# Weighing the modulation on VectorE, Hyena's filter inside the feed-forward, and a rearranged front of layer 1 in an eight-core backbone kernel

## The chip, the cores and the metric

One Trainium2 chip, eight cores, one launch; each core computes 1,024 tokens with its own copy of all weights. The metric is device time in microseconds (us) of the slowest core; lower is better.

## What is computed

Two trunk layers over feature-major activations (1,024 features, 1,024 tokens a core). What bears on the change:

```python
def adaln(cond, w_mod, b_mod):                 # per layer: six rows of 1,024
    m = jax.nn.silu(cond) @ w_mod + b_mod
    return jnp.split(m, 6, axis=-1)
# layer 0: norm, modulate, projection, gated conv | RG-LRU, out projection, dense SwiGLU
# layer 1: norm, modulate, projection, latent attention | Hyena, out projection, experts
def hyena_filter(...):                         # depends on weights only, not on tokens
    hid = jnp.sin(z @ w1 + b1); hid = jnp.sin(hid @ w2 + b2)
    hf = hid @ w3                              # times decay; divided by its sum of magnitudes
y_d = x0 * long_conv(x1 * vv, kfilt, hy_bias)  # here: products with DFT tables Fk, Fz, iF
```

A vector of shift, scale and gate is needed in turn by norm, out projection and feed-forward of each layer, so each of the twelve groups of 1,024 columns of the two `w_mod` has a due place in the program.

## The kernel before

The program is written by hand for five instruction streams (TensorE, ScalarE, VectorE, GpSimd, SyncE) with semaphores: `at` waits for an event, `sig` announces it, `fence` waits for the end of a stage on the engines named. Each stream is in order, so the text of the program is its schedule; there is no planner. The stages on TensorE: sums of squares and `adaln(0, 0, 4)`; the gated convolution's projections (L501) with VectorE's work between them; the RG-LRU, eight turns; `adaln(0, 4, 10)`; `out_proj(0)` (L521), evicted on VectorE with the gate (L1324); norm 1 and `adaln` for ten more loads; two feed-forward units of 11 steps (four projections of eight matmuls each, L501) and 16 down products of 11 matmuls (L560); norm 2; the latent projections of layer 1 and two small norms (L673); the Hyena projections and short convolutions of 12 channel chunks (ScalarE L1136, L1141, L1146, VectorE L1513 to L1524); `adaln(1, 6, 12)`; eight transposed blocks (L697); the filter (L706, L716, L721); the products with `Fk`, `Fz` (L736) and `iF` (L752); then values, attention, the second out projection, router and experts, which the change leaves alone (a bank less in the out projection aside).

**Weights** go through a ring of six buffers of 1 MB in the order of the list `LOADS`; a load waits until the buffer's last use six entries earlier. GpSimd issues them (L1799, cast from float32 to bf16 on the way, queue q0), SyncE issues the tables `Fk`, `Fz`, `iF` (L1981, bf16 already, queue q1). `w_mod` is 24 entries of the ring: `adaln` (L481) waits for each and does 32 matmuls with one moving column. Queue q0 also carries `casts` (L1818): 36 pieces of expert weights, some 1.4 MB each, written back to memory as bf16 between other loads; pieces 0 to 4 beside the RG-LRU, 5 to 8 in the feed-forward, 8 to 21 behind it, 22 to 35 when the Hyena products end. SyncE loads the input, 19 small constants, and in order: the context tensors after the fence of norm 2, the stores of the caches, the first tables, the filter's constants after the short convolutions, tables, the decay (eight pieces, two buffers), the remaining tables.

Between the latent part and the convolutions all engines wait for fence `p1`, which includes SyncE's receipt of the store of `ckvn` (L2017, L2020), because GpSimd clears `Uh` (L1894) over its memory. In the convolutions ScalarE copies chunk k (L1146) only after VectorE finished it, and only then drains chunk k+1.

## Time and profile before

| | |
|---|---|
| time, median of 3 runs | 1899.07 us (1896.27 to 1899.96) |
| the profiled execution | 1906.91 us; span of its slowest core (4) 1905.9 us |
| spans of the eight cores | 1865.6 to 1905.9 us, granted clock 0.857 to 0.869 |
| TensorE, VectorE, ScalarE, GpSimd busy | 72%, 32%, 33%, 14% of the span |
| queue q0 / q1 | 206.87 MB, 68.5% of 16 engines' time / 51.51 MB, 9.8% |

Busy shares are averages over the whole span. The profile's rows give starts from the span's beginning; "idle" in brackets is what the engine waited just before, and who ended it.

### The profile page before, as it was taken

The numbers are of one execution on the slowest core, as the hardware profiler recorded it, in microseconds if no ns is written. First come the engines' busy times: TensorE is split into PE (matmuls) and PEld (weight loads), VectorE is DVE, ScalarE is ACT, GpSimd is POOL, SyncE is SP. The second block draws the span as 40 slices with busy tenths as digits, with TensorE's granted clock in tenths as the row PEclk, the third lists the DMA queues.
The fourth block names the chain that finished last, engine by engine and source line by source line (L and its number), as shares of the span: only waits on it lengthen the run. The fifth ranks groups of instructions, "written<-read, shape, count | busy, mean of one in ns | idle before, by whom it ended". The sixth has DMA issues, their size and how long they took to land.

```text
span 1905.9 us, 18976 instructions; the slowest of 8 cores (1865.6 to 1905.9 us)
## 1 busy us (share of the span) xinstructions
PE 1381.4 (72%) x6804; PEld 631.0 (33%) x6921; DVE 617.6 (32%) x780; ACT 637.9 (33%) x861; POOL 265.7 (14%) x287
## 2 busy tenths in 40 slices
PE   2669881859999866423597899979363989989980
PEld 0223331324444222121243344434031444444440
DVE  0435993221222312502353155442120211112216
ACT  2306882141011434421220555540461222222212
POOL 1022333010000101100003000001013111111103
PEclk9879995969999878755598899999586999999995
DMA  9969958999986899999345999929906175987418
GB/s 182 131 87 134 109 63 107 147 135 129 122 94 64 93 130 130 116 158 133 102 133 76 115 110 108 114 37 152 154 2 170 50 272 176 341 288 279 185 56 264
DMA packets 147916, 259.60 MB, mean 136 GB/s; under 512 B 20867, under 2 KB 100867, under 8 KB 145008
## 3 DMA queue, kind: packets, MB, share of 16 engines
q0 software_dynamic: 121200, 206.87, 68.5%
q1 hardware_dynamic: 26624, 51.51, 9.8%
q8 instruction: 58, 0.95, 0.2%
q14 instruction: 34, 0.28, 0.1%
HBM read 491.35 MB, written 79.72 MB: 300 GB/s over the span
## 4 chain that ended last, share of the span: by engine, by line
PE 56%; DMA 16%; issue 11%; DVE 6%; ACT 6%; SPq 4%; POOL 2%; DVEq 0%; ACTq 0%; POOLq 0%
PE ps L501 13%; PE ps L930 10%; PE ps L521 5%; PE ps L942 4%; PE ps L560 4%; DMA wt<-exw_up,ix 4%; SPq L1981 3%; PE ps L736 3%; PE ps L602 3%; DMA ring<-l_w_mod 2%; PE ps L817 2%; PE ps L815 2%; PE ps L828 2%; PE ps L830 2%; DMA ring<-l_w_in 2%
## 5 line engine op out<-in xcount | busy, mean ns | idle before, releaser
L501 PE MATMUL ps<-h,ring 128*128 128x512 bf16 (+1 forms) x1422 | 343.6, 399 | 69.2 <-DVE ymix L1386 18.5
L930 PE MATMUL ps<-wt,hT 128*128 128x512 bf16 (+1 forms) x1081 | 234.1, 368 | 16.1 <-DMA wt<-exw_up,ix 13.5
L501 PEld LDWEIGHTS ps<-h,ring 128*128 128x128 bf16 (+1 forms) x1456 | 146.9, 102 | 266.8 <-issue 116.9
L930 PEld LDWEIGHTS ps<-wt,hT 128*128 128x128 bf16 x1104 | 107.2, 99 | 122.2 <-issue 24.1
L1752 DVE TENSOR_TENSOR aexp<-sgm,ps 128x512 bf16<-128x512 f32 (+1 forms) x69 | 44.4, 644 | 284.4 <-PE ps L930 223.9
L1215 ACT ACTIVATE pT<-ps 128x1024 bf16<-128x1024 f32 x96 | 98.2, 1024 | 83.5 <-PE ps L817 83.5
L942 PE MATMUL ps<-wt,aT 128*128 128x512 bf16 x490 | 110.8, 379 | 1.7 <-ACT aT L1246 0.8
L977 ACT ACTIVATE sq<-x 128x512 bf16<-128x512 f32 x64 | 34.7, 616 | 219.2 <-PE ps L489 85.8
L1263 ACT ACTIVATE sgm<-ps 128x512 f32<-128x512 f32 (+1 forms) x69 | 38.8, 562 | 196.7 <-PE ps L930 189.4
L521 PE MATMUL ps<-ymix,ring 128*128 128x512 bf16 x376 | 86.2, 390 | 15.3 <-DVE ymix L1622 9.4
L481 PE MATMUL ps<-siluc,ring 128*128 128x1 bf16 x768 | 22.1, 165 | 101.9 <-DMA ring<-l_w_mod 79.5
L489 PE MATMUL ps<-sq,ones_bf 128*128 128x512 bf16 x62 | 30.1, 538 | 73.5 <-ACT sq L977 41.3
L1012 ACT ACTIVATE sgt<-ps 128x512 f32<-128x512 f32 x44 | 26.2, 597 | 159.7 <-PE ps L501 159.7
L560 PE MATMUL ps<-actt,ring 128*128 128x512 bf16 x345 | 75.9, 379 | 0.4
L817 PE MATMUL ps<-qr,kr_all 128*128 128x512 bf16 x192 | 74.2, 387 | 2.3 <-ACT kn L1199 1.2
L815 PE MATMUL ps<-qn,kn 128*128 128x512 bf16 x185 | 71.3, 385 | 2.9 <-DVE at L1610 1.4
L1337 DVE TENSOR_TENSOR actt<-sgt,ps 128x512 bf16<-128x512 f32 x44 | 30.3, 688 | 131.4 <-PE ps L501 131.4
L942 PEld LDWEIGHTS ps<-wt,aT 128*128 128x128 bf16 x506 | 49.5, 98 | 58.1 <-issue 1.0
L1317 DVE TENSOR_TENSOR nt<-x,rstd 128x512 f32<-128x512 f32 x64 | 43.1, 691 | 75.1 <-ACT rstd L982 49.1
L602 PE MATMUL ps<-U,dg 128*128 128x512 f32 x128 | 60.3, 625 | 4.5 <-ACT av L1057 2.9
L828 PE MATMUL ps<-pT,v 128*128 128x512 bf16 x187 | 56.4, 381 | 6.8 <-DVE obs L1618 4.5
L521 PEld LDWEIGHTS ps<-ymix,ring 128*128 128x128 bf16 x384 | 38.4, 100 | 62.7 <-issue 20.1
(276 smaller groups left out, 1861.7 us busy)
## 6 DMA issues: line engine op xcount, KB each, us to landing
ring<-l_w_mod POOLq DMA_DIRECT2D x24, 1024.0 KB, 32.2
exw_gate<-l_exp_gate POOLq DMA_DIRECT2D x12, 1408.0 KB, 67.7
exw_up<-l_exp_up POOLq DMA_DIRECT2D x12, 1408.0 KB, 89.0
yrows<-ysb SPq DMA_DIRECT2D x23, 512.0 KB, 3.0
ring<-l_w_in POOLq DMA_DIRECT2D x11, 1024.0 KB, 13.5
exw_down<-l_exp_down POOLq DMA_DIRECT2D x6, 1536.0 KB, 82.3
exw_down<-l_exp_down POOLq DMA_DIRECT2D x6, 1280.0 KB, 65.0
ring<-l_w_out POOLq DMA_DIRECT2D x8, 768.0 KB, 25.1
```

Of the source, the lines that this page charges most:

```text
L501: i = mm(out[0:M, :], v[:, kc, col:col + M], H(kc, hh), start=(kc == 0), stop=(kc == 7))
L521: i = mm(PS[u % 8][:], v[:, kc, o2 * 128:(o2 + 1) * 128], ym[kc][:, HS[hh]], start=(kc == 0), stop=(kc == 11))
L560: i = mm(PS[u % 8][:], v[:, kc, o2 * 128:(o2 + 1) * 128], actt0[kc][:, HS[hh]], start=(kc == 0), stop=(kc == 10))
L602: i = mm(PS[7 * j % 4 * 2 + hh], dg[j % 2][:, k, :], U4[:, k + hh * 512:k + (hh + 1) * 512], start=(k == 0), stop=(k == 3))
L736: i = mm(PS[(f % 2) * 4 + 2 * w + part][:], fv[:, c, col:col + 128], SD(part, c) if w == 0 else ZTM(c), start=(c == 0), stop=(c == 7))
L815: mm(PS[2 * pair + hh], kn[hd_ % 2][:, kt * 128:(kt + 1) * 128], qn[hd_ % 2][:, HS[hh]], start=True, stop=False)
L817: i = mm(PS[2 * pair + hh], kr_all[:, kt * 128:(kt + 1) * 128], qr[hd_ % 2][:, HS[hh]], start=False, stop=True)
L828: mm(PS[4 + hh], vt[kt][:, hd_ * 128:(hd_ + 1) * 128], p_[:, HS[hh]], start=(kt == 0), stop=(kt == NKT - 1))
L930: i = mm(PS[v % 2 * 2 + k][:, 0:w], hT[s % 2][:, kc * 128:(kc + 1) * 128], ex(s, (EXG, EXU)[k] + (kc * 1408 + c0) * 2, w), start=(kc == 0) ...
L942: i = mm(PS[6 + hh], aT[s % 2][:, kc * 128:(kc + 1) * 128], ex(s, EXD + (kc * 1024 + hh * 512) * 2, 512), start=(kc == 0), stop=(kc == 10))
L1215: av_(out=pT[k % 4][:], in_=P2[(kt + max(0, min(4, (kt - 1) // 2))) % 2], func=AF.Exp, scale=SC).then_inc(*sig("pT", (hd_, kt)))
L1981: d(out=rtile(name, k, n), in_=src).then_inc(*sig(rsem(name), name, by=16))
```

## The change

The modulation: `w_mod` leaves the ring. SyncE loads it as float32 in 48 pieces of 1 MB (`mod_weights`, 4 KB rows, three buffers `wsb`); VectorE scales each row block by its element of silu(c) and adds up (`weigh`, two instructions over 1,024 columns each); when eight blocks are in, `mod_sums` adds over partitions with eight float32 matmuls against a column of ones. The pieces are spread: 0 to 7 ahead of norm 0, 8 to 11 in the gated convolution, 12 to 19 in `out_proj(0)`, 20 to 47 in the feed-forward. The filter is computed in steps of the feed-forward, whose projections use banks 0 to 4 of PSUM instead of all eight; its tiles lie in memory of their own there and `rS` among the constants. In layer 1's front the context copies come late, squares are taken from PSUM, the two roots are 1,024 wide, gains are applied on VectorE, VectorE clears only `Uh`'s edges, fence `p1` no longer includes SyncE, and the convolutions' copy of chunk k follows the drain of chunk k+1. `casts` 5 to 8 move behind the feed-forward.

```diff
+MODBANK = (2, 2, 7, 7, 7, 5, 5, 5, 5, 5, 5, 5)
+MODCOL = (0, 8, 16, 24, 32, 48, 0, 8, 16, 24, 32, 40)
...
-        def adaln(L, g0, g1, bank):
...
-                pe.wait_ge(*at(rsem(("wm%d" % L, g)), ("wm%d" % L, g)))
-                v = rtile(("wm%d" % L, g), 8, 512)
-                for oc in range(4):
-                    col = g * 4 + oc
-                    for kc in range(8):
-                        i = mm(PS[bank][:, col:col + 1], v[:, kc, oc * 128:(oc + 1) * 128], siluc[:, kc:kc + 1],
-                               start=(kc == 0), stop=(kc == 7))
-                i.then_inc(*sig("modmm", (L, g), ("rfree", ("wm%d" % L, g))))
+        def mod_sums(g):
+
+            pe.wait_ge(*at("wgh", (g, 7)))
+            for c in range(8):
+                col = MODCOL[g] + c
+                i = mm(PS[MODBANK[g]][:, col:col + 1], wac[g % 2][:, c * 128:(c + 1) * 128], one1[:], start=True, stop=True)
+            i.then_inc(*sig("modmm", g))
...
+                if n == 1 and hh == 1:
+                    mod_sums(4)
...
+                        if L == 0 and u == 12:
+                            mod_sums(3)
...
+        def filter_step(un, jj):
+
+            if un == 0 and jj in (1, 6):
+                li = jj // 6
+                pe.wait_ge(*at("fcst", "all"))
+                if li:
+                    pe.wait_ge(*at("hid", 0))
+                for hh in range(2):
+                    mm(PS[6 + hh][0:64, :], (fw1, fw2)[li][0:(33, 64)[li], :], (zin, hid[0])[li][0:(33, 64)[li], HS[hh]],
+                       start=True, stop=True).then_inc(*sig("mlp", (li, hh)))
+            elif un and jj < 8:
+                pe.wait_ge(*at("hid", 1))
+                pe.wait_ge(*at("w3", 1))
+                for k in (2 * jj, 2 * jj + 1):
+                    if k >= 2:
+                        pe.wait_ge(*at("hft", k - 2))
+                    mm(PS[6 + k % 2][:], hid[1][:, jj * 128:(jj + 1) * 128], fws[:, k % 2 * 512:(k % 2 + 1) * 512],
+                       start=True, stop=True).then_inc(*sig("hf", k))
+            elif un and jj == 10:
+                pe.wait_ge(*at("hft", 15))
+                for j in range(4):
+                    for pc_ in range(8):
+                        pe.wait_ge(*at("hab", pc_))
+                        i = mm(PS[7][:, j:j + 1], hab[pc_][:, j * 128:(j + 1) * 128], ones_bf[:, 0:1], start=(pc_ == 0),
+                               stop=(pc_ == 7))
...
-                        free_ffn(u - 8)
+                        free_ffn(u - 5)
...
+                    filter_step(un, jj)
+                    if jj in ((5, 9), (3, 7, 10))[un]:
+                        mod_sums((5 + (jj - 5) // 4, 8 + (jj - 3) // 3)[un])
...
+                if g == 2:
+                    mod_sums((7, 11)[un])
...
         pe.wait_ge(*at("th", (7, 3)))
-        adaln(0, 4, 10, 0)
-        pe.wait_ge(*at("mod", (0, 16)))
+        mod_sums(2)
...
-        adaln(0, 10, 12, 4)
-        adaln(1, 0, 6, 5)
         pe.wait_ge(*at("lnv", (1, 1)))
-        pe.wait_ge(*at("mod", (1, 0)))
+        pe.wait_ge(*at("mod", (0, 24)))
...
+                pe.wait_ge(*at("cqr", (3 + s, hh)))
...
-                    mm(PS[2 * s + hh][:], ones_bf[:], sqs[(6 * s + n * hh + c) % 3][:], start=(c == 0),
+                    mm(PS[(6, 0)[s] + hh][:], ones_bf[:], sqs[2 * (3 * s + c) + hh], start=(c == 0),
...
-        pe.wait_ge(*at("rst", (1, 1, 0)))
+        pe.wait_ge(*at("rst", (1, 0)))
+        pe.wait_ge(*at("rt2", 1))
...
-        adaln(1, 6, 12, 7)
         for tc in range(8):
-            if tc == 7:
-                pe.wait_ge(*at("mod", (1, 24)))
...
-        pe.wait_ge(*at("fcst", "all"))
-        for li in range(2):
...
                     act.wait_ge(*at("fgu", (un, jj, hh)))
-                    av_(out=sgt0[k % 3][:], in_=PS[(60 * un + 4 * jj + hh) % 8][:], func=AF.Silu).then_inc(
+                    av_(out=sgt0[k % 3][:], in_=PS[(60 * un + 4 * jj + hh) % 5][:], func=AF.Silu).then_inc(
                         *sig("sg", (un, jj, hh), ("end", ("ff%d" % un, "act"))))
+                filter_step(un, jj)
...
-        act.wait_ge(*at("ctx", "all"))
-        for c in range(2):
...
-        for s, n, nf, gain in ((0, 3, 384, qn_g), (1, 2, 256, kvn_g)):
-            src = cq if s == 0 else ckr
...
-        fence(act, "p1", ("pe", "act", "dve", "sp"))
+                av_(out=dst[0:M, HS[hh]], in_=PS[(2 * k + hh) % 8][0:M, :], func=AF.Copy).then_inc(*sig("cqa", (k, hh)))
+                if k < 5:
+                    av_(out=sqs[2 * k + hh], in_=PS[(2 * k + hh) % 8], func=AF.Square).then_inc(
+                        *sig("sqs", (k // 3, hh, k % 3), ("cqr", (k, hh))))
+        for s, n, nf in ((0, 3, 384), (1, 2, 256)):
+            act.wait_ge(*at("sss", (s, 1, n - 1)))
+            av_(out=rsts[s][:], in_=P2[(3, 0)[s]], func=AF.Ln, bias=EPS, scale=1.0 / nf).then_inc(*sig("rst", (s, 0)))
+            act.wait_ge(*at("rst", (s, 0)))
+            av_(out=rsts[s][:], in_=rsts[s][:], func=AF.Exp, scale=-0.5).then_inc(*sig("rst", (s, 1)))
+        act.wait_ge(*at("ctx", "all"))
+        act.wait_ge(*at("krz", 0))
+        for c in range(2):
+            av_(out=ckva[c][:, 0:LCTX], in_=ctxf[:, c, :], func=AF.Copy).then_inc(*sig("ctxc", c))
+        av_(out=kr_all[0:64, 0:LCTX], in_=ctxk[:], func=AF.Copy).then_inc(*sig("ctxc", 2))
+        for c in range(2):
+            act.wait_ge(*at("ckvn", c))
+            av_(out=ckva[c][:, LCTX:LK], in_=ckvn[:, c, :], func=AF.Copy).then_inc(
+                *sig("ckva", c, ("end", ("p1", "act"))))
...
+        fence(act, "p1", ("pe", "act", "dve"))
...
+            if k < 4 or k % 2 == 0:
+                act.wait_ge(*at("cvs", (k, 4)))
+                dst = ym[8 + k] if k < 4 else zf[(k - 4) // 2]
+                av_(out=dst[:], in_=cvh[k % 2][:], func=AF.Copy).then_inc(*sig("uca", k, ("uc", k)))
...
-            if k < 4 or k % 2 == 0:
-                act.wait_ge(*at("cvs", (k, 4)))
...
+            if k:
+                conv_copy(k - 1)
...
-        act.wait_ge(*at("fcst", "all"))
...
+        fence(act, "p1", ("sp",))
...
+        def weigh(n):
+
+            g, q = divmod(n, 4)
+            a_, w = wac[g % 2], wsb[n % 3]
+            dve.wait_ge(*at("ws%d" % (n % 3), n))
+            for i in range(2):
+                kc = 2 * q + i
+                if kc == 0:
+                    if g >= 2:
+                        dve.wait_ge(*at("modmm", g - 2))
+                    ts(out=a_[:], in0=w[:, 0, :], scalar1=siluc[:, 0:1], scalar2=None, op0=ALU.mult).then_inc(
+                        *sig("wgh", (g, 0)))
+                else:
+                    dve.wait_ge(*at("wgh", (g, kc - 1)))
+                    stt(out=a_[:], in0=w[:, i, :], scalar=siluc[:, kc:kc + 1], op0=ALU.mult, in1=a_[:],
+                        op1=ALU.add).then_inc(*sig("wgh", (g, kc)))
...
+                if L == 0:
+                    weigh(12 + oc)
...
+            if un == 0 and jj in (2, 3, 4):
+                filter_sin(0, 2 * jj - 4, 2 * jj - 2)
+            elif un == 0 and jj in (7, 8, 9):
+                filter_sin(1, 2 * jj - 14, 2 * jj - 12)
+            elif un:
+                if jj < 8:
+                    filter_taps(jj)
+                if 2 <= jj <= 9:
+                    filter_absmax(jj - 2)
...
+                weigh(20 + 14 * un + jj)
+                filter_step(un, jj)
+                if un == 0 and jj == 6:
+                    modulation(0, 40, 48, 5)
...
+                if oc < 3:
+                    weigh(31 + 14 * un + oc)
...
+        for n in range(8):
+            weigh(n)
...
+            weigh(8 + j)
...
-        modulation(0, 16, 40, 0)
+        modulation(0, 16, 24, 2)
         out_proj(0)
         fence(dve, "inB", ("pe", "act", "dve", "pool", "sp"))
+        modulation(0, 24, 40, 4)
         norm(1)
-        modulation(0, 40, 48, 4)
-        modulation(1, 0, 24, 5)
...
+        dve.wait_ge(*at("sabs", 3))
+        v.reciprocal(out=rS[:], in_=PS[7][:, 0:4]).then_inc(*sig("rS", 0))
+        modulation(1, 0, 48, 11)
...
+        dve.wait_ge(*at("rst", (0, 1)))
+        for c in range(3):
+            stt(out=cqn[c][:], in0=cq[c][:], scalar=qn_g[:, c:c + 1], op0=ALU.mult, in1=rsts[0][:], op1=ALU.mult).then_inc(
+                *sig("cqn", c))
+        dve.wait_ge(*at("rst", (1, 1)))
+        for c in range(2):
+            stt(out=ckvn[:, c, :], in0=ckr[c][:], scalar=kvn_g[:, c:c + 1], op0=ALU.mult, in1=rsts[1][:],
+                op1=ALU.mult).then_inc(*sig("ckvn", c))
...
+            v.memset(Uh[i][:, 0:T + 2:T + 1], 0.0).then_inc(*sig("uhz", i, ("end", ("p1", "dve"))))
+        fence(dve, "p1", ("act", "dve"))
...
-        dve.wait_ge(*at("fcst", "all"))
...
+        fence(dve, "p1", ("sp",))
...
-            casts(5 + 2 * un, 7 + un)
...
-        modw(0, 0, 4)
...
-        modw(0, 4, 5)
...
-            if j in (2, 3, 6):
-                modw(0, *{2: (5, 6), 3: (6, 7), 6: (7, 9)}[j])
-        modw(0, 9, 10)
         for q in range(4):
             load(("wo0", q), wview(W["l0_w_out"], 0, 12, q * 256, 256), 12, 256)
-        modw(0, 10, 12)
-        modw(1, 0, 6)
...
-        casts(8, 13)
-        modw(1, 6, 8)
+        casts(5, 12)
         fence(pool, "n2", ("act", "dve"))
         g.memset(kr_all[64:128, :], 0.0).then_inc(*sig("krz", 0))
-        fence(pool, "p1", ("pe", "act", "dve", "sp"))
-        for i in range(2):
-            g.memset(Uh[i][:], 0.0).then_inc(*sig("uhz", i))
-        casts(13, 17)
-        modw(1, 8, 12)
+        fence(pool, "p1", ("pe", "act", "dve"))
+        casts(12, 17)
         casts(17, 22)
...
+        def mod_weights(n0, n1):
+
+            for n in range(n0, n1):
+                g, q = divmod(n, 4)
+                if n >= 3:
+                    sp.wait_ge(*at("wgh", ((n - 3) // 4, (n - 3) % 4 * 2 + 1)))
+                d(out=wsb[n % 3][:], in_=wview(W["l%d_w_mod" % (g // 6)], q * 256, 2, g % 6 * 1024, 1024)).then_inc(
+                    *sig("ws%d" % (n % 3), n, by=16))
+
         for c in range(8):
-            d(out=x[:, c, :], in_=xv[:, c, :]).then_inc(*sig("xin", c, ("xin", "all"), by=16))
+            d(out=x[:, c, :], in_=xv[:, c, :]).then_inc(*sig("xin%d" % c, 0, by=16))
+            if c in (1, 3, 5):
+                mod_weights(c // 2, c // 2 + 1)
...
+        mod_weights(3, 12)
         sp.wait_ge(*at("u4z", 0))
         d(out=Hs, in_=zero_d).then_inc(*sig("hz", 0, by=16))
...
-        fence(sp, "n2", ("act", "dve"))
+
+        fence(sp, "inB", ("pe", "act", "dve", "pool"))
+        mod_weights(12, 20)
+        sp.wait_ge(*at("op", (0, 7, 1)))
+        for i, (t, src) in enumerate([(zin, zin_d), (fw1, W["l1_hy_f_w1"]), (fw2, W["l1_hy_f_w2"]),
+                                      (fw3, W["l1_hy_f_w3"]), (fb1, W["l1_hy_f_b1"]), (fb2, W["l1_hy_f_b2"])]):
+            d(out=t[:], in_=src).then_inc(*sig("fcst", i, ("fcst", "all"), by=16))
+        dv = decay_d.rearrange("(c p) n -> p c n", p=128)
+        for c in range(8):
+            if c == 2:
+                mod_weights(20, 36)
+            if c >= 2:
+                mod_weights(34 + c, 35 + c)
+                sp.wait_ge(*at("hft", 2 * (c - 2) + 1))
+            d(out=dec[c % 2][:], in_=dv[:, c, :]).then_inc(*sig("dec%d" % (c % 2), c, by=16))
+        mod_weights(42, 48)
+        fence(sp, "ff1", ("pe", "act", "dve"))
+        d(out=rcos[:], in_=ropecos_d).then_inc(*sig("rope", 0, by=16))
...
         d(out=ctxf[:], in_=ctx_ckv_d.rearrange("(c p) t -> p c t", p=128)).then_inc(*sig("ctx", 0, by=16))
         d(out=ctxk[:], in_=ctx_kr_d).then_inc(*sig("ctx", "all", by=16))
...
-        sp.wait_ge(*at("ckvn", (1, 1)))
+        sp.wait_ge(*at("ckvn", 1))
         d(out=ckv_out_d.rearrange("(c p) t -> p c t", p=128), in_=ckvn[:]).then_inc(*sig("kro", 1, by=16))
+        tables(0, 1)
         sp.wait_ge(*at("kro", 1))
         sp.wait_ge(*at("krm", "all"))
         sp.h.nop().then_inc(*sig("spe", 1, ("end", ("p1", "sp"))))
-        tables(0, 1)
-        fence(sp, "p2", ("pe", "act", "dve"))
-        for i, (t, src) in enumerate([(zin, zin_d), (fw1, W["l1_hy_f_w1"]), (fw2, W["l1_hy_f_w2"]),
-                                      (fw3, W["l1_hy_f_w3"]), (fb1, W["l1_hy_f_b1"]), (fb2, W["l1_hy_f_b2"])]):
-            d(out=t[:], in_=src).then_inc(*sig("fcst", i, ("fcst", "all"), by=16))
-        tables(1, 3)
-        dv = decay_d.rearrange("(c p) n -> p c n", p=128)
-        for c in range(8):
-            if c >= 2:
-                sp.wait_ge(*at("hft", 2 * (c - 2) + 1))
-            d(out=dec[c % 2][:], in_=dv[:, c, :]).then_inc(*sig("dec%d" % (c % 2), c, by=16))
-        tables(3, 4)
+        tables(1, 4)
```

## Rows read from the trace of the kernel before

**Rows 1.** The page's chain that ended last, by engine.
```profile
PE 56%; DMA 16%; issue 11%; DVE 6%; ACT 6%; SPq 4%; POOL 2%; DVEq 0%; ACTq 0%; POOLq 0%
```
**Rows 2.** Windows: PE, PEld, DVE, ACT, POOL busy (instructions), clock, DMA share, GB/s.
```profile
311.00:330.00 19.00, 1.99 (x64) 2.01 (x66) 1.04 (x4) 0.00 (x0) 5.87 (x7) 0.50 1.19 148
530.00:645.00 115.00, 113.73 (x519) 51.63 (x528) 27.74 (x39) 13.13 (x22) 10.42 (x12) 1.00 0.68 76
...
945.00:1031.00 86.00, 84.16 (x376) 37.88 (x384) 41.22 (x64) 13.70 (x20) 2.12 (x3) 0.98 0.41 92
...
645.00:908.00 263.00, 122.05 (x568) 49.87 (x574) 73.32 (x102) 99.95 (x147) 19.89 (x24) 0.68 1.02 132
```
**Rows 3.** Timeline of the start: input, constants, modulation, first projections.
```profile
25.29 4.26 ACT L977 ACTIVATE sq<-x 128x512 bf16<-128x512 f32 x8 [20.19 <-DMA x<-xT]
47.47 0.23 DVE L1351 TENSOR_SCALAR nconva<-conva,flags 128x12 f32<-128x12 f32 x1 [45.42 <-DMA n<-l_norm]
...
70.51 7.07 PE L501 MATMUL ps<-h,ring 128*128 128x512 bf16 x31 [0.72 <-DMA ring<-l_w_in]
```
**Rows 4.** DMA queues in the window 8 to 33: packets, MB, share.
```profile
q0 software_dynamic: 2175, 2.20, 64.6%
q1 hardware_dynamic: 2136, 3.26, 44.8%
```
**Rows 5.** Groups of instructions with their mean ns.
```profile
L1513 DVE SCALAR_TENSOR_TENSOR cvh<-Uh,hsw,cvh 128x1024 f32<-128x1024 f32 x24 | 30.8, 1284 | 47.5 <-ACT cvh L1141 46.2
L1416 DVE TENSOR_SCALAR a<-a 128x1024 f32<-128x1024 f32 x16 | 10.9, 683 | 20.3 <-ACT a L1064 20.3
L1556 DVE TENSOR_TENSOR ymix<-ps,dec 128x512 bf16<-128x512 f32 x16 | 10.6, 686 | 37.2 <-DMA dec<-decay 32.7 <-PE ps L716 4.5
```
**Rows 6.** Timeline, out projection and the feed-forward's first units, with their waits.
```profile
311.06 4.04 POOL L1799 DMA_DIRECT2D ring<-l_w_out  x4
330.21 43.46 PE L521 MATMUL ps<-ymix,ring 128*128 128x512 bf16 x188 [5.36 <-DMA ring<-l_w_out]
387.21 11.38 ACT L995 ACTIVATE h<-nt,mod,gs 128x512 bf16<-128x512 f32 x16
419.68 5.56 PE L501 MATMUL ps<-h,ring 128*128 128x512 bf16 x25 [1.60 <-DMA ring<-l_ffn_up]
```
**Rows 7.** Timeline, float32 matmuls: LRU convolution, filter, and transposes.
```profile
139.01 7.11 PE L602 MATMUL ps<-U,dg 128*128 128x512 f32 x16 [1.59 <-DVE U L1395]
839.96 5.15 PE L697 MATMUL ps<-ident,zf 128*128 128x128 f32 x32
```
**Rows 8.** Timeline, layer 1's front: feed-forward's end to the short convolutions' end.
```profile
645.26 4.27 ACT L977 ACTIVATE sq<-x 128x512 bf16<-128x512 f32 x8 [41.70 <-DVE x L1342]
691.70 12.85 PE L501 MATMUL ps<-h,ring 128*128 128x512 bf16 x47 [9.49 <-ACT cq L1095]
741.96 1.85 POOL L1894 MEMSET Uh<- 128x1026 f32 x2 [38.02 <-SPq L2020]
816.73 1.23 DVE L1524 TENSOR_TENSOR zf<-cvh,zf 128x1024 f32<-128x1024 f32 x1
839.11 0.99 PE L481 MATMUL ps<-siluc,ring 128*128 128x1 bf16 x32 [10.21 <-DMA ring<-l_w_mod]
```
**Rows 9.** DMA queues, windows 780 to 813, 862 to 891 (two), 910 to 921, 731 to 741.
```profile
q0 software_dynamic: 2847, 4.03, 104.9%
...
q0 software_dynamic: 1013, 2.77, 82.9%
q1 hardware_dynamic: 1010, 0.96, 17.3%
...
q1 hardware_dynamic: 2050, 2.29, 69.4%
...
q1 hardware_dynamic: 272, 1.05, 30.6%
```
**Rows 10.** Timeline, the filter's wait for the decay and the first Hyena product.
```profile
921.21 1.29 DVE L1556 TENSOR_TENSOR ymix<-ps,dec 128x512 bf16<-128x512 f32 x2 [30.61 <-DMA dec<-decay]
945.35 4.89 PE L736 MATMUL ps<-ymix,ring 128*128 128x512 bf16 x14 [0.93 <-DVE rS L1569]
```

311 lines of the change are left out of this document (123 added, 188 removed).

## The prediction

> **What bounds the kernel now.** The chain that ended last [rows 1] is 56% TensorE and 16% DMA. So neither engine speed nor bandwidth alone decides; it has to be asked stage by stage which one ends last. The windows [rows 2] answer that. In the feed-forward TensorE is busy for 113.7 of 115 us, and DMA for 68%: TensorE bound. At 311 to 330 TensorE does 2 us of work in 19 while DMA is over 100%: it waits for `w_mod` and `w_out`. From 645, where the feed-forward ends, to 908 DMA runs at 102% and TensorE is busy for 122 of 263 us, and not until 945 does the first Hyena product start [rows 10]. The Hyena products then take 86 us at DMA 41%, TensorE bound again. The last 875 us aren't touched. I count times behind the feed-forward from its end, 645, as D = 0; the first Hyena product is then at D = 300 and its last at D = 386.
>
> **Part 1, the start: +26 us.** Before, the input (4.2 MB, q1) landed at 25.3, the constants at 47.4, and the third weight load let the projections go on at 70.5, four units in [rows 3]. Now q1 has 4.2 MB of input and three 1.05 MB pieces ahead of the constants and five pieces behind them, 12.6 MB, and q0 three loads. Rates: beside each other, q1 moved 3.26 MB in 25 us at 44.8%, so 291 GB/s of its own time, and q0 2.2 MB at 64.6%, 136 GB/s [rows 4]. Until 25.3 q1 moved some 190 GB/s of wall time. So the input and three pieces are in at about 41 (6.3 MB at 190 behind the 1 MB of the first 8 us). The constants took 22 us behind the input before; q0 is nearly done now, I take 13: 54. Five pieces at 291 GB/s are 18 us: 72. The last weighing, eight float32 sums (16 records, 0.16 us each at the transposes [rows 7], 5 us at half the clock), the additions and the paced sequence of h (0.71 us a chunk, 16 chunks: [rows 6] has 11.38 us for them) put the fifth projection unit at 97 instead of 70.5. Bounds: +15, if the constants cost 4 us and the sums 2; +35, if the constants keep their 22 us.
>
> The Trainium skill, DMA: Bandwidth & Descriptors (Anatomy of one DMA), fits a transfer at 2.0 us plus bytes at 436 GB/s. By it the 12.6 MB would take 29 us instead of the 43 of my rate, and this part would cost an estimated 12 us, not 26. The rows give 291, and the measurement stands in the sum.
>
> **Part 2, gated convolution and RG-LRU: 0.** Four weighings of 2.5 us (an instruction of 1,024 columns takes 1.284 us, the first of a group 0.683 [rows 5]) go behind VectorE's last work of a turn, where it idles some 7 us for the next projections. Without that cover: 10 us.
>
> **Part 3, out projection: 0 (-11 to +8).** The wait for modulation loads goes: `w_out` is issued at 311.06 [rows 6] with nothing ahead of it. But SyncE issues pieces 12 to 14 at the same moment. An engine seems to alternate between queues by packet: 4 KB pieces got 190 GB/s while 1 KB loads got 70 [rows 4]; `w_out` has packets of 512 B and gets less. Its first load lands at 320, the second waits behind pieces until 342, and the rest follows; 22 us of q0 and 29 us of q1 must pass in all. I let the stage end at 374, as before. Behind VectorE's eviction of each chunk stands a weighing; seven banks hide it (4.0 us of VectorE for 5.2 of TensorE).
>
> **Part 4, start of the feed-forward: -21.** Before, ten loads of `w_mod` stood ahead of the ring's first feed-forward weights, and the third unit started at 419.68 though h was complete at 398.6 [rows 6]. Now the weights follow `w_out` at once and are in by 378. Four units end at 402.6 instead of 423.2. What is late next is h itself.
>
> **Part 5, the feed-forward: +36.** It stays TensorE bound, so TensorE's additions count in full. Float32 matmuls: 16 records in 7.11 us are 0.444 a record and two records a matmul of 512 columns [rows 7]. The filter has 4 and 16 such: 20 x 0.89 = 18 us, and 32 short ones, 1: 19. Seven `mod_sums` of eight matmuls, 16 records at the transposes' 5.15/32 = 0.16: 2.6 us, rounded to 17 for seven. Bounds 26 and 46. VectorE has per step two products, a weighing and, in the second unit, two taps and a maximum: 1.4 + 2.5 + 1.9 = 5.8 us for TensorE's 7.0 to 8.8, so five banks suffice. DMA: 28 pieces at 3.6 us, 101, and 17.3 MB of ring loads at 136 GB/s, 127, and 9 for decay: 237 of 267 us. It fits, because pieces 5 to 8 of the casts are gone from here.
>
> **Part 6, from D = 0 to the last Hyena product: -72.** On the engines this is much more. ScalarE no longer waits for context tensors ahead of the drains (9.5 us), the store's receipt leaves the path (TensorE had begun on the convolutions before it; clearing waited 38 us for SyncE until 741.96), the copy one later makes VectorE the limit at some 46 us for twelve chunks instead of 76 (744 to 818), the wait for `w_mod` until 839.11 goes [rows 8], and so does the whole filter, with its 30.6 us wait for decay [rows 10]. I get the convolutions at D = 65, transposes done at D = 119, and with the tables there the end would be D = 210.
>
> But the tables aren't there. Behind the feed-forward stand 17 casts now, 24.4 MB, and a ring load: at 4.03 MB in 33 us, 122 GB/s [rows 9], 208 us; before, it was 14 casts and six `w_mod` loads, about as much. Beside casts, q1 got 0.96 MB in 29 us, 33 GB/s, while q0 kept 95 [rows 9]; with the casts gone it moved 208 GB/s. The first tables are issued at D = 63, behind the store of `ckvn`, 10 us [rows 9]. At 33 to 38 GB/s they land at D = 104, 134, 164, 195, 226, 255. The casts end at about 255 too, and the last two tables and `iF` follow at 5 us each. The products wait for each pair; the third pair starts at 255, the fourth ends at 284, `iF` takes 27.8: D = 312, with cold starts 314, for 386 before. Bounds: 285 (tables at 50 GB/s) and 335 (all at 33, a colder TensorE).
>
> **Sum.** 26 + 0 + 0 - 21 + 36 - 72 = -31; 1905.9 - 31 = 1875 for the span. The profiled execution took 1906.91, 7.8 over the median of 1899.07; in terms of that median I forecast 1868.
>
> **Rivals.** *Tables in time.* If q1 keeps a fair share beside the casts, the products end at D = 215 and the time is 100 us shorter, 1768. For it: the engines' own path supports it. Against: 33 GB/s in 29 us of direct evidence. Chance 0.1. By the skill's 436 GB/s (same section) the 24.4 MB of casts would be a matter of 56 us, and this rival would hold; 122 GB/s in the rows says otherwise.
>
> *Weighing starves, slower than before.* In each feed-forward step `weigh` stands ahead of VectorE's next product. If a piece takes longer than a step, 7.2 to 8.8 us, VectorE stalls with the banks full and TensorE behind it. The decisive rate is 146 GB/s (1.05 MB in 7.2 us). The store of `ckvn`, also long rows on q1, got 105 beside other load [rows 9], 10 us a piece; 22 steps would lose 2.1 us each, 46, and five chunks of the out projection 4.8 each, 24: 70 us in all, 1938. Against it: 190 GB/s beside ring loads of just this kind. Chance 0.15.
>
> *Costs eat the gain.* Start at +35, out projection +8, feed-forward +46, tables at the slow bound -51: +17; a mix of these leaves 1890 to 1905. Chance 0.12. That the waits for modulation merely move (sums late for `mod`) is in it: each group is weighed at least two steps ahead of its sum.
>
> **Numbers.** The forecast has 0.63; its own range is 1835 to 1895. A measurement here tells 0.2%, 4 us, from no change. Faster: 0.63 + 0.1 + 0.06; the same 0.04; slower 0.15 + 0.02. The range, 1800 to 1920, leaves out the tables-in-time case and the worse half of starving, under 0.2 together.
>
> **What would show it.** First projection with five units at 95 to 100, not 70. `wgh` pieces landing in under 6 us in the feed-forward, with TensorE above 97% busy for some 267 us. DMA above 100% for 250 us behind it, 33 to 40 GB/s for the tables, and TensorE waiting for `ring<-Fk` and `ring<-Fz` between pairs of products. The forecast is wrong if VectorE waits for `wsb` in the feed-forward, or if the products run through without gaps.

## The result and the profile after

The changed kernel took 1881.39 us (median of 21 runs) beside 1896.95 us for the kernel before; the ratio is 0.9918, 95% interval 0.9904 to 0.9932. In some runs the cores of one die show a lower granted clock and take some per cent longer; ratios leave these runs out, medians don't. The change makes the kernel faster by 0.8%, 15.6 us, half of the 31 that were forecast. The profiled execution took 1886.98 us, 5.6 over its median; that of before was 10.0 over the 21 runs' median.

The page after, its span, busy shares, queues and chain (columns as in the page of before):

```profile
span 1885.9 us, 18186 instructions; the slowest of 8 cores (1852.1 to 1885.9 us)
...
PE 1421.3 (75%) x6345; PEld 640.2 (34%) x6345; DVE 727.4 (39%) x874; ACT 626.9 (33%) x843; POOL 241.0 (13%) x261
...
q0 software_dynamic: 96240, 181.70, 55.8%
q1 hardware_dynamic: 39680, 101.84, 18.3%
...
PE 61%; issue 10%; DMA 9%; DVE 7%; another core or an unknown queue 5%; ACT 4%; SPq 3%; POOL 1%; DVEq 0%; ACTq 0%; POOLq 0%
```

Against [rows 1] DMA fell from 16% to 9% of the chain and TensorE rose from 56% to 61%. But the chain is that of core 1, and core 4 was the slowest before. The spans and granted clocks of three cores after (before: 1888.6, 1865.6 and 1905.9 us):

```profile
core 0: 1852.1 us, clock 0.873
core 1: 1885.9 us, clock 0.867
...
core 4: 1868.4 us, clock 0.877
```

Core 4 gained 37.5 us, core 1 lost 20.3, the mean of eight gained some 20.5. So the stages have to be compared on all cores. The table is worked out from the first or last start of one line in each stage, for core 4, on whose rows the forecast was built, and as the mean of the eight cores:

| change of each stage, us | forecast | core 4 | mean of 8 |
|---|---|---|---|
| to the last RG-LRU scan (before 305.0; mean 305.1) | +26 | +23.2 | +23.8 |
| from there to the feed-forward's end (339.4; 336.0) | +15 | +20.9 | +29.9 |
| from there (D = 0) to the last Hyena product (385.1; 381.1) | -72 | -72.9 | -68.7 |
| all behind it (876.4; 867.3) | 0 | -8.7 | -5.5 |
| sum | -31 | -37.5 | -20.5 |

But for a bank less in the second out projection the last stage holds no part of the change. In the six kernels of the experiments whose program is the same from the Hyena products on (`light_start`, `light_out`, `filter_bf16`, `old_copy`, `start_order`, `w_out_first`) it took 857.2 to 866.0 us on the mean of the cores, so one kernel's profile differs from another's by more than these 5.5 us, and they are not shown to be an effect.

**The start** on core 4, VectorE's timeline and then TensorE's (start, us, engine, line, operation, idle before):

```profile
56.50 2.67 DVE L1311 SCALAR_TENSOR_TENSOR wac<-wsb,siluc,wac 128x1024 f32<-128x1024 f32 x2 [15.73 <-DMA wsb<-l_w_mod]
...
64.71 8.24 DVE L1311 SCALAR_TENSOR_TENSOR wac<-wsb,siluc,wac 128x1024 f32<-128x1024 f32 x6 [0.45 <-DMA wsb<-l_w_mod]
```

```profile
73.10 3.54 PE L486 MATMUL ps<-one,wac 128*128 128x1 f32 x16 [10.23 <-DVE ident_bf L1439]
79.39 1.29 PE L507 MATMUL ps<-h,ring 128*128 128x512 bf16 x2 [2.75 <-ACT h L1005]
80.89 22.18 PE L507 MATMUL ps<-h,ring 128*128 128x512 bf16 x62 [0.21 <-ACT h L1005]
```

The constants arrive within the wait of 15.7 us, the last weighing ends at 73, the sums take 3.5, and the fifth of eight units of the projection starts halfway through the last row, at about 92. It was 70.5 [rows 3].

**The out projection** on core 4, TensorE:

```profile
345.55 13.04 PE L529 MATMUL ps<-ymix,ring 128*128 128x512 bf16 x48 [31.66 <-DMA ring<-l_w_out]
359.61 10.52 PE L529 MATMUL ps<-ymix,ring 128*128 128x512 bf16 x48 [1.02 <-DMA ring<-l_w_out]
371.01 10.52 PE L529 MATMUL ps<-ymix,ring 128*128 128x512 bf16 x48 [0.88 <-DMA ring<-l_w_out]
...
390.40 12.80 PE L529 MATMUL ps<-ymix,ring 128*128 128x512 bf16 x48 [7.20 <-DMA ring<-l_w_out]
```

Each quarter waits for its load; before, one row of 188 matmuls had a single wait of 5.36 [rows 6]. Counted from the last RG-LRU scan, the last of these matmuls ends 6.3 us later than before on core 4 (75.0 for 68.7) and 8.0 later on the mean of the cores (73.9 for 65.9).

**The feed-forward.** Windows of core 1 and core 4 (PE, PEld, DVE, ACT, POOL busy, clock, DMA share, GB/s), then TensorE's groups of core 4 from 440 to 690:

```profile
core 1: us, PE busy (x) PEld busy (x) DVE busy (x) ACT busy (x) POOL busy (x), PEclk, DMA share, GB/s
450.00:535.00 85.00, 85.00 (x328) 36.66 (x327) 44.83 (x51) 15.44 (x24) 5.15 (x5) 0.80 0.62 146
535.00:680.00 145.00, 145.00 (x646) 65.54 (x644) 75.28 (x95) 21.50 (x38) 9.94 (x11) 0.94 0.77 172
...
core 4: us, PE busy (x) PEld busy (x) DVE busy (x) ACT busy (x) POOL busy (x), PEclk, DMA share, GB/s
450.00:535.00 85.00, 85.00 (x407) 40.10 (x406) 58.43 (x66) 12.91 (x20) 7.73 (x8) 1.00 0.92 196
535.00:680.00 145.00, 145.00 (x699) 68.40 (x698) 75.89 (x96) 21.49 (x38) 10.87 (x11) 1.00 0.83 163
```

```profile
L507 PE MATMUL ps<-h,ring 128*128 128x512 bf16 x646 | 141.8, 379 | 0.0
...
L560 PE MATMUL ps<-fws,hid 64*128 64x512 f32 x32 | 15.8, 615 | 0.0
L486 PE MATMUL ps<-one,wac 128*128 128x1 f32 x112 | 13.2, 247 | 0.0
```

TensorE is busy all the time, on either core. But on core 1 the granted clock is 0.80 for 85 us and it does 328 matmuls where core 4, at 1.00, does 407; on core 0 it is 325 at 0.80. From the last scan to the end of the feed-forward these two took 382.7 and 391.5 us, the other six 354 to 361.

**Hyena** on core 4, whose feed-forward ends at 688.5, and the DMA queues from 870 to 900 (packets, MB, share of time):

```profile
802.77 3.61 PE L746 MATMUL ps<-ymix,ring 128*128 128x512 bf16 x16 [0.99 <-ACT h L1173]
822.84 6.42 PE L746 MATMUL ps<-h,ring 128*128 128x512 bf16 x16 [16.45 <-DMA ring<-Fz]
...
877.09 4.91 PE L746 MATMUL ps<-h,ring 128*128 128x512 bf16 x16 [19.63 <-DMA ring<-Fz]
...
929.11 6.19 PE L746 MATMUL ps<-h,ring 128*128 128x512 bf16 x16 [24.17 <-DMA ring<-Fz]
...
957.41 5.70 PE L746 MATMUL ps<-ymix,ring 128*128 128x512 bf16 x16 [15.20 <-DMA ring<-Fk]
...
973.31 27.79 PE L762 MATMUL ps<-ring,Ys 128*128 128x512 bf16 x128
1009.66 0.58 PE L776 MATMUL ps<-ring,ckva 128*128 128x512 bf16 x1 [8.56 <-DMA ring<-l_wv]
```

```profile
q0 software_dynamic: 1293, 2.81, 80.0%
q1 hardware_dynamic: 1291, 1.30, 20.5%
```

TensorE waits for six of the eight tables, all but the first `Fk` and the last `Fz`. The four `Fz` land at D = 134, 189, 241 and under 275, forecast were 134, 195, 255 and 265; the last product ends at D = 312.6. Queue q1 moves one packet for each of q0, and its packets are the 1 KB rows of the tables: 43 GB/s here, and 36 from 830 to 860 (1.08 MB in 30 us).

### The profile page after: what moved, and what is told of

Its sections match the earlier page's. It is cut to its first block, busy times and chain, and to the rows that moved or that the text cites. A ratio compares the mean times of both kernels' runs of the same rounds, so it can differ in the third digit from the quotient of the medians.

```text
span 1885.9 us, 18186 instructions; the slowest of 8 cores (1852.1 to 1885.9 us)
## 1 busy us (share of the span) xinstructions
PE 1421.3 (75%) x6345; PEld 640.2 (34%) x6345; DVE 727.4 (39%) x874; ACT 626.9 (33%) x843; POOL 241.0 (13%) x261
## 3 DMA queue, kind: packets, MB, share of 16 engines
q1 hardware_dynamic: 39680, 101.84, 18.3%
## 4 chain that ended last, share of the span: by engine, by line
PE 61%; issue 10%; DMA 9%; DVE 7%; another core or an unknown queue 5%; ACT 4%; SPq 3%; POOL 1%; DVEq 0%; ACTq 0%; POOLq 0%
PE ps L507 17%; PE ps L940 10%; PE ps L952 4%; PE ps L598 4%; PE ps L529 4%; DMA wt<-exw_up,ix 4%; PE ps L746 4%; PE ps L642 2%; DMA ring<-l_w_out 2%; PE ps L825 2%; PE ps L827 2%; PE ps L838 2%; SPq L2048 2%; PE ps L840 2%
## 5 line engine op out<-in xcount | busy, mean ns | idle before, releaser
L507 PE MATMUL ps<-h,ring 128*128 128x512 bf16 (+1 forms) x1456 | 369.6, 414 | 34.5 <-DVE ymix L1477 18.5
L940 PEld LDWEIGHTS ps<-wt,hT 128*128 128x128 bf16 x1104 | 106.5, 98 | 117.4 <-issue 18.3
L529 PE MATMUL ps<-ymix,ring 128*128 128x512 bf16 x384 | 94.8, 414 | 51.9 <-DMA ring<-l_w_out 42.4
L1218 ACT ACTIVATE pT<-ps 128x1024 bf16<-128x1024 f32 x96 | 98.4, 1024 | 85.8 <-PE ps L827 85.8
L1311 DVE SCALAR_TENSOR_TENSOR wac<-wsb,siluc,wac 128x1024 f32<-128x1024 f32 x84 | 107.6, 1281 | 42.8 <-DMA wsb<-l_w_mod 37.8
L598 PE MATMUL ps<-actt,ring 128*128 128x512 bf16 x352 | 79.9, 390 | 0.0
L746 PE MATMUL ps<-h,ring 128*128 128x512 bf16 x128 | 35.9, 444 | 56.5 <-DMA ring<-Fz 56.4
L825 PE MATMUL ps<-qn,kn 128*128 128x512 bf16 x192 | 73.9, 385 | 5.0 <-ACT pT L1218 2.0
L827 PE MATMUL ps<-qr,kr_all 128*128 128x512 bf16 x192 | 73.9, 385 | 0.0
L746 PE MATMUL ps<-ymix,ring 128*128 128x512 bf16 x128 | 35.6, 441 | 44.9 <-DMA ring<-Fk 43.9
```

Of the source, the lines that this page charges most:

```text
L507: i = mm(out[0:M, :], v[:, kc, col:col + M], H(kc, hh), start=(kc == 0), stop=(kc == 7))
L529: i = mm(PS[u % 7][:], v[:, kc, o2 * 128:(o2 + 1) * 128], ym[kc][:, HS[hh]], start=(kc == 0), stop=(kc == 11))
L598: i = mm(PS[u % 5][:], v[:, kc, o2 * 128:(o2 + 1) * 128], actt0[kc][:, HS[hh]], start=(kc == 0), stop=(kc == 10))
L746: i = mm(PS[(f % 2) * 4 + 2 * w + part][:], fv[:, c, col:col + 128], SD(part, c) if w == 0 else ZTM(c), start=(c == 0), stop=(c == 7))
L825: mm(PS[2 * pair + hh], kn[hd_ % 2][:, kt * 128:(kt + 1) * 128], qn[hd_ % 2][:, HS[hh]], start=True, stop=False)
L827: i = mm(PS[2 * pair + hh], kr_all[:, kt * 128:(kt + 1) * 128], qr[hd_ % 2][:, HS[hh]], start=False, stop=True)
```

## The experiments

The theory: behind the feed-forward the time hangs on the order in which bytes get through the DMA engines, which take a packet of each queue in turn, and no longer on the engines' work. The rivals: another limit of q1, engines slower than worked out, costs elsewhere that are absorbed. The time that a kernel gains over the changed one is the difference of two ratios, which is uncertain by 7 to 9 us. In the table the marks are means of eight cores of each profiled execution. "Scan" is the last RG-LRU scan, "FF" the time from it to the feed-forward's end, and the D columns give the first product with `Fk`, the last with `iF` and the attention's first matmul (L776).

| kernel | ratio to before, 95% | scan | FF | first | last | attention |
|---|---|---|---|---|---|---|
| before | 1 | 305.1 | 336.0 | 296.4 | 381.1 | 392.1 |
| changed kernel | 0.9918 (0.9904-0.9932) | 328.9 | 365.9 | 113.4 | 312.4 | 323.2 |
| long_rows | 0.9807 (0.9762-0.9853) | 328.3 | 357.9 | 113.3 | 243.0 | 308.7 |
| casts_in_ffn | none given | 329.8 | 366.3 | 113.9 | 275.4 | 286.5 |
| casts_late | 1.1160 (1.1094-1.1227) | 328.9 | 358.4 | 113.3 | 196.0 | 206.9 |
| light_start | 0.9795 (0.9756-0.9834) | 310.3 | 360.2 | 113.2 | 312.3 | 323.4 |
| light_out | 0.9858 (0.9824-0.9892) | 329.3 | 351.7 | 113.4 | 310.1 | 320.9 |
| filter_bf16 | 0.9845 (0.9810-0.9880) | 329.0 | 349.2 | 113.6 | 310.0 | 320.9 |
| old_copy | 0.9896 (0.9853-0.9939) | 330.1 | 359.1 | 141.4 | 309.2 | 320.0 |
| start_order | 0.9854 (0.9809-0.9899) | 322.6 | 359.0 | 113.2 | 313.0 | 323.9 |
| w_out_first | 0.9870 (0.9838-0.9902) | 328.6 | 352.4 | 113.2 | 312.5 | 323.5 |
| comb2 | 0.9349 (0.9316-0.9382) | 328.9 | 363.5 | 113.6 | 198.2 | 210.8 |
| comb3 | 0.9369 (0.9339-0.9399) | 323.1 | 374.4 | 113.8 | 199.6 | 215.3 |
| comb4 | 0.9320 (0.9284-0.9357) | 323.5 | 365.1 | 113.7 | 198.3 | 214.5 |

### Long rows for Fk and Fz

The two tables are laid out anew on the host, and the load reads them so:

```diff
-    load((nm, p), t.rearrange("(c p) n -> p c n", p=128)[:, :, p * 512:(p + 1) * 512], 8, 512)
+    load((nm, p), t[p * 128:(p + 1) * 128, :].rearrange("p (c n) -> p c n", c=8), 8, 512)
```

> The tables Fk and Fz are laid out on the host so that each partition's 8 KB of a load are one row; nothing else is changed. Theory: the DMA engines take one packet of each queue in turn. In the changed kernel q0 moved 1,079 packets (2.88 MB) and q1 1,079 (1.09 MB) in the same 30 us, so a 1 KB row travels beside 2.7 KB of cast. With rows of 4 KB or more a table (1.05 MB) should land in 6 to 12 us instead of 23 to 31, the last Hyena product should end at D = 215 to 240 instead of 312 (D counts from the end of the feed-forward), and then the attention's weights, which stand behind the casts, end last at about D = 250: 45 to 80 us off the time. Rival: the rate of q1 is set by something else than the size of its packets, such as the share that the casts leave in time; then the tables stay at 33 to 38 GB/s, the last product at D = 305 to 315, and the time moves by less than 5 us.

The queues on core 5 from 780 to 800, where `Fk` and `Fz` come, and from 860 to 890, where `iF` comes, and TensorE's waits:

```profile
q1 hardware_dynamic: 417, 3.06, 54.6%
q0 software_dynamic: 446, 1.01, 43.7%
...
q0 software_dynamic: 954, 2.60, 69.6%
q1 hardware_dynamic: 955, 1.91, 30.3%
```

```profile
878.32 1.86 PE L762 MATMUL ps<-ring,Ys 128*128 128x512 bf16 x4 [14.82 <-DMA ring<-iF]
...
1004.69 13.33 PE L776 MATMUL ps<-ring,ckva 128*128 128x512 bf16 x48 [66.49 <-DMA ring<-l_wv]
```

The theory holds at three sizes of row. Packets still come nearly one for one (417 and 446), and 3.06 MB in 417 packets are 7.3 KB each: the tables move at 153 GB/s where 1 KB rows got 43, and `iF`, whose rows are 2 KB, at 64. No product waits for `Fk` or `Fz` any more; the last product, held by `iF`, ends at D = 243 on the mean. The expected 45 to 80 us didn't come: 21 did. The attention's weights stand behind the casts and land at D = 309, not 250, because what q1 gets earlier, q0's casts get later (50 GB/s in the first window, where the changed kernel has 95). In the changed kernel these two waits, one behind the other, ended within 11 us of each other, so the attention starts only 14.5 us earlier.

The Trainium skill, DMA: Bandwidth & Descriptors (Queues, rings and completion order), says that each DMA engine goes round the queue rows it has work for, packet by packet. The equal counts in the windows above (1,293 and 1,291; 954 and 955) agree, and bytes over counts give 1.0 and 2.0 KB for a packet of q1 there, one row of its table.

### Three casts back in the feed-forward

```diff
                 load(("fu", un, b), wview(wu, 0, 8, c0 + c, n), 8, n)
+            casts(5 + 2 * un, 7 + un)
...
-        casts(5, 12)
+        casts(8, 12)
```

> Casts 5 to 7 are issued in the feed-forward again, as in the kernel before, instead of behind it. Theory: the end of the Hyena products is set by when the casts end and let the last tables through; three casts of 1.44 MB at 122 GB/s are 35 us, so the last product ends at D = 280 to 290 instead of 312, and the feed-forward, TensorE bound at 100%, stays as long (within 4 us): 20 to 30 us off the time. Rival: the modulation's pieces have filled the room in the feed-forward (DMA share 0.92 in its first half on cores 2 to 7), so it waits for its down weights or for the weighing and gets 15 to 35 us longer, and the time stays within 5 us or grows.

The last product comes 37 us earlier, about the three casts' length at 122 GB/s (35 us, [rows 9]), and so does the attention. Of that 8 us are given back in the feed-forward, which takes 358.5 us on the mean at full clock (`long_rows`, `casts_late` and `old_copy`) and 366.3 here: on five of eight cores TensorE waited 3.5 to 18.0 us for the down weights, which stand behind two casts on q0, as on core 1:

```profile
530.18 31.18 PE L598 MATMUL ps<-actt,ring 128*128 128x512 bf16 x132 [17.97 <-DMA ring<-l_ffn_down]
```

Only two of the seven runs count, 1849.49 and 1856.63 us, too few for an interval; the median of all seven was 1859.27, and that of the kernel before on the same chip 1900.14 us. Both stories had a part: the rival's wait exists, at a fifth of the gain.

### All seventeen casts behind the attention's weights

```diff
-        casts(5, 12)
...
-        casts(12, 17)
-        casts(17, 22)
...
-        casts(22, 36)
+        casts(5, 36)
```

> All 17 casts between the feed-forward and the Hyena products are issued behind the attention's four weight loads instead. Theory: without casts the tables land in 5 us each and the engines' own path ends the last Hyena product at D = 205 to 220, as forecast for tables in time. Then 31 casts of 1.44 MB at the 109 GB/s of the later stretch take about 410 us from D = 190, and layer 1's w_out, behind them on the queue, lands about 50 us later than now, so the time grows by 20 to 70 us. Rival: the front and the products themselves take longer than the 210 us worked out, and the last product ends at D over 260 even without casts.

Without casts the last product ends at D = 196.0, 116 us earlier: the engines' own path is even shorter than the 210 that I had worked out. The time grew by 11.6%, far over the 20 to 70 us expected, and not for `w_out`. Core 4, TensorE's and VectorE's waits (us in total, times, longest), and GpSimd's timeline:

```profile
DVE at L1661 <- DMA qr<-mk_r: 389.4, 1, 389.4
...
PE ps L799 <- DVE at L1662: 362.7, 1, 362.7
```

```profile
1255.94 1.47 POOL L1869 DMA_DIRECT2D exw_up<-l_exp_up  x2 [346.87 <-issue]
...
1259.10 1.85 POOL L1938 MEMSET qr<- 128x1024 bf16 x2
```

GpSimd issued 27 casts in 21 us and then stood for 347 us before it issued the 28th. What it waited for the trace doesn't say; queue q0 moved 37.4 MB at 110 GB/s meanwhile (910 to 1250 us). The clearing of `qr`, next on its stream, waited with it, the masks behind that, VectorE's rotation behind those, and with it the attention. Both theories missed this.

### Five pieces fewer at the start, five fewer in the out projection

`light_start` (pieces 3 to 7 not loaded) and `light_out` (pieces 15 to 19) have the same edit with other numbers:

```diff
+                if 3 <= n < 8:
+                    continue
...
-            dve.wait_ge(*at("ws%d" % (n % 3), n))
+            if not 3 <= n < 8:
+                dve.wait_ge(*at("ws%d" % (n % 3), n))
```

> Pieces 3 to 7 of the modulation's weights, 5.2 MB, aren't loaded; their weighings use pieces 0 to 2 again, so the modulation's first 16 columns are other numbers. Theory: the start is bound by the bytes of q1, 5.2 MB at 291 GB/s are 18 us; the fifth projection unit starts at 75 to 82 instead of 97, every later mark up to the end of the feed-forward moves by as much, and the time falls by 15 to 22 us. Rival: the start is bound by VectorE's eight weighings and the sums (20 and 5 us), or the delay is absorbed by a later wait for w_out or for the tables; then the unit moves by under 8 us, or the time by under 8 us although the unit moved.

The scan comes 18.6 us earlier, as 5.2 MB at 291 GB/s say [rows 4], FF stays that of full clock (360.2), D stays, and the time falls by 1.2% of before, 23 us. The start is paid in bytes of q1, and it is passed on in full.

> Pieces 15 to 19 of the modulation's weights, 5.2 MB of q1's traffic in the out projection, aren't loaded; their weighings use pieces 12 to 14 again, so that part of the modulation of the feed-forward's norm is other numbers. Theory: w_out, in packets of 512 B, waits packet for packet behind 4 KB pieces; the out projection now takes 74 us from the last RG-LRU output to its last eviction, 12 more than in the kernel before, and without five pieces it and the start of the feed-forward come 8 to 14 us earlier, which stays to the end of the feed-forward: the time falls by 6 to 14 us. Rival: w_out is slow by itself, or TensorE is bound by its clock there (0.83 to 0.95), and nothing moves by over 3 us.

FF is 351.7 us, 7 less than in the executions with the same feed-forward at full clock (357.9 in `long_rows`, 358.4 in `casts_late`, 359.1 in `old_copy`), and the time falls by 0.6%, 11 us. So five of the eight pieces beside `w_out` cost 7 us.

### The filter's last layer in bfloat16

```diff
-    fws = m.put("fws", [64, 1024])
-    hid = [m.put(f"hid{i}", [64, T]) for i in range(2)]
+    fws = m.put("fws", [64, 1024], BF16)
+    hid = [m.put("hid0", [64, T]), m.put("hid1", [64, T], BF16)]
```

> The last layer of Hyena's filter is computed with bfloat16 operands instead of float32, which changes its rounding. Theory: the feed-forward is bound by TensorE, so its additions count in full; a float32 matmul of 512 columns took 0.89 us, a bfloat16 one 0.22, so sixteen of them give back 10 to 11 us of the feed-forward's second unit, and since everything behind it counts from its end, the time falls by 8 to 12 us. Rival: the feed-forward is held by something else in those steps, VectorE's weighing and taps or the DMA of the pieces, and it gets shorter by under 4 us.

FF is 9 to 10 us shorter and the time falls by 0.7%, 14 us. On core 4 the layer's matmuls take 4.8 us instead of 15.8, so TensorE's additions in the feed-forward count nearly in full. What a float32 matmul of 512 columns costs is in the group of L560 above: 32 records, 15.8 us, 0.99 us for each of 16, where the forecast had 0.89.

### The copy in its old place

```diff
-            if k:
-                conv_copy(k - 1)
+            conv_copy(k)
```

> The short convolutions' copy is put back to its place of before, right behind its chunk instead of one chunk later. Theory: the convolutions take some 30 us longer, and the first Hyena product starts 25 to 32 us later, but it and its successors wait for the tables anyway, so the last Hyena product ends within 4 us of D = 312 and the time stays within 4 us: this part of the change is worth nothing here. Rival: the late first products hold the ring's slots, so the later tables are issued later too, and the time grows by 10 to 30 us.

The first product is 28 us later, the last 3 earlier, and the ratio's interval holds that of the changed kernel. The 28 us of the copy are real on the engines and worth nothing that these runs can tell while the tables come so late.

### Two orders of loads

`start_order` holds two of the first projections' weight loads back, `w_out_first` the modulation's pieces:

```diff
         for p in range(3):
+            if p:
+                pool.wait_ge(*at("wgh", (p - 1, 3)))
             load(("inA", p), wview(W["l0_w_in"], 0, 8, p * 512, 512), 8, 512)
```

```diff
+        sp.wait_ge(*at(rsem(("wo0", 1)), ("wo0", 1)))
         mod_weights(12, 20)
```

> The second and third weight load of the first projections wait until pieces 1 and 5 of the modulation are weighed; nothing else is changed on the changed kernel. Theory: the start is set by the order of its bytes, not by their amount. In the changed kernel q0 and q1 moved packet for packet (892 and 898 in 17 us, 1,089 and 1,099 in the next 16), so weights that aren't needed until 97 took 37 to 50% of the engines' time from pieces that are; alone, q1 moved 4.06 MB in 15 us, 270 GB/s. With 4.2 MB of q0's 6.3 MB later, the last piece is weighed at 60 to 67 instead of 75 and the fifth unit starts 7 to 14 us earlier; the time falls by 6 to 13 us. Rival: the constants' small loads or VectorE's weighing set the start, and the last weighing moves by under 3 us; or the late weights are now what the projections wait for.

The scan comes 6.3 us earlier on the mean (9 to 11 on cores 2, 5 and 6, 0 on core 4) and the time falls by 0.6%, 12 us. The theory's 7 to 14 is just missed: the wait in which the constants arrive is still 13.3 us on core 4, where it was 15.7, and the last load held back is issued at 63, before the last piece is weighed at 68, and takes turns with it.

> SyncE issues the modulation's pieces 12 to 19 only when the second load of w_out has landed; nothing else is changed on the changed kernel. Theory: without five of those pieces the feed-forward ended 6 to 13 us earlier, so packets of 512 B beside 4 KB pieces are what makes the out projection longer; with the first two loads of w_out alone on the engines the first product starts 3 to 7 us earlier, the projection's end comes 3 to 10 us earlier, and so does the time. Rival: the bytes are needed in the out projection anyway; the pieces then hold the last two loads or the weighings, which stand behind VectorE's evictions, and the end of the projection moves by under 3 us.

```profile
341.92 33.35 PE L529 MATMUL ps<-ymix,ring 128*128 128x512 bf16 x144 [29.91 <-DMA ring<-l_w_out]
```

On core 4 three quarters of the out projection run without a gap. FF is 352.4 us, 6.1 under the 358.5 of full clock with every byte still moved, and the time falls by 0.5%, 9 us. So the order of these bytes, not their amount, is what part 3 of the change costs.

### Together

```diff
+            casts(5 + 2 * un, 7 + 2 * un)
...
-        casts(5, 12)
+        casts(9, 12)
...
-        casts(17, 22)
+        casts(17, 19)
...
-        casts(22, 36)
+        for q in range(2):
+            load(("wo1", q), wview(W["l1_w_out"], 0, 12, q * 256, 256), 12, 256)
+        casts(19, 36)
...
-        for q in range(4):
+        for q in range(2, 4):
             load(("wo1", q), wview(W["l1_w_out"], 0, 12, q * 256, 256), 12, 256)
```

`comb2` is this with long rows for `Fk`, `Fz` and `iF`.

> Four things on the changed kernel: rows of 8 KB for Fk, Fz and iF, casts 5 to 8 issued in the feed-forward, casts 19 to 21 behind the attention's weights, and the first two loads of layer 1's w_out ahead of those casts. Theory: with long rows the last product ended at D = 242 to 245 instead of 312, held by iF, whose 2 KB rows went packet for packet beside the casts (955 and 954 in 30 us), and then TensorE waited 66 us for the attention's weights, until D = 312. Now the last product should end at D = 197 to 205, as without casts, and the weights, with ten casts ahead of them instead of seventeen, should be in by D = 215 to 235, so the attention starts 80 to 100 us earlier; of that 10 to 30 us are given back where the other 17 casts hold the second half of w_out: 1790 to 1815 us. Rival: the casts only move; their DMA time is needed by then, so layer 1's out projection or the experts' first loads start as late as before and the time stays over 1845 us.

```profile
801.27 3.61 PE L746 MATMUL ps<-ymix,ring 128*128 128x512 bf16 x16 [1.00 <-ACT h L1173]
...
859.46 25.24 PE L762 MATMUL ps<-ring,Ys 128*128 128x512 bf16 x116 [0.18 <-DVE Ys L1637]
897.01 12.99 PE L776 MATMUL ps<-ring,ckva 128*128 128x512 bf16 x48 [12.31 <-DMA ring<-l_wv]
```

On core 4 the products run through, and the attention starts at D = 210.8 on the mean, 112 us before that of the changed kernel. None of it is given back behind: 1771.54 us, 6.5% less than before, and the last matmul of layer 1's second out projection starts 110 us earlier too (D = 498.4, it was 607.9). Only the feed-forward is 5 us longer than at full clock (363.5). Of its edits only the long rows of `Fk` and `Fz` and three of the casts were run alone, and none on the kernel before, where TensorE did 84.16 us of work in the 86 us of the Hyena products [rows 2] and so had no tables to wait for. This version beats both kernels and computes the same in the same precision.

> The four things of the earlier combination (8 KB rows of the tables, casts 5 to 8 in the feed-forward, casts 19 to 21 behind the attention's weights, half of w_out ahead of them) with the later weights at the start and the later pieces in the out projection. Theory: all behind the start counts from it, so the gains add: 1771 less 6 to 13 and less 3 to 10, 1748 to 1762 us. Rival: the gains overlap, as casts 0 to 4 and the other loads of q0 then fall later against them, and the time stays above 1765.

> The same with the last layer of Hyena's filter in bfloat16, which changes its rounding. Theory: TensorE bounds the feed-forward, so the 11 us of this layer come off here as they did on the changed kernel alone: 8 to 13 us less than the combination without it. Rival: with casts in the feed-forward DMA is the nearer bound there, and under 4 us are left of it.

`comb3` adds the two orders, `comb4` the bfloat16 layer. The rival won for `comb3`: its scan is 5.8 us earlier than that of `comb2`, but FF is 11 longer. On all eight cores TensorE waits 12.4 to 22.9 us for the down weights, `comb2` on three cores 2.5 to 9.9. Core 3:

```profile
526.66 30.75 PE L598 MATMUL ps<-actt,ring 128*128 128x512 bf16 x132 [22.35 <-DMA ring<-l_ffn_down]
```

The pieces held back in the out projection and the casts now meet in the first half of the feed-forward, and DMA ends last there: its share is 1.05 from 440 to 526 on core 3, while TensorE is busy for 64 of 86 us. `comb4` against `comb3` gives 0.5%, 9 us, and an FF 9.3 us shorter: the layer lies in the second half, where TensorE still bounds.

## Why the prediction was right or wrong

**Direction and mechanism hold.** The large gain is in part 6, and its working is what happened: the tables come at 36 to 43 GB/s beside casts for the 33 to 38 forecast, the stretch is shorter by 72.9 us on core 4 for 72, and the last product ends at D = 312.6 for 312. That the end agrees within 1 us is in part luck: the third `Fz` landed 14 us sooner than forecast, and then TensorE waited 15 us for the last `Fk`, where the forecast had no wait; the products with the tables end at D = 285 for the forecast's 284. `casts_late` shows that the same path without casts ends at D = 196, so the rival of tables in time had its end 19 us too late (215). It was ruled out for the right reason, the rate beside casts, and `long_rows` shows what sets that rate: the size of the packets.

**The weighing doesn't starve**, though one of its signs came. A piece landed 10.0 us after its issue in the feed-forward (median of 23 on core 4), not in under 6, and this is the 10 us at which the rival wanted 2.1 us of stall in each step. VectorE waited 1.0 us for pieces in its largest group of weighings there (48 instructions). The three buffers let the next pieces be under way meanwhile, which is the likely reason; no run varied their number.

**Part 1** was sized at +26; it is +23 on core 4 and +24 on the mean, with the fourth piece, behind the constants, weighed from 56.5 and the last by 73. The Trainium skill's fit, DMA: Bandwidth & Descriptors (Anatomy of one DMA), would have made it an estimated 12; the trace disagrees. The page gives the fit for DMAs that GpSimd issues, and the pieces are issued by SyncE. The 190 and 70 GB/s that the prediction quotes with [rows 4] are of a narrower window: from 8 to 25 us q1 moved 3.19 MB and q0 1.07, 188 and 63 GB/s. **Part 2**: the four weighings in the gated convolution left no mark of their own in the scan, which moved by a little more than the first projections (21 us).

**Part 3 is the term that was mis-sized**: 0, where it costs 6 to 8 (6.3 us on core 4, 8.0 on the mean, measured at the projection's end). I had seen that `w_out` would wait behind pieces and still let the stage end at 374, the value that suited the old end; less the 23.2 us by which all starts later, it ends at 380. `light_out` (-7) and `w_out_first` (-6.1) both give about that back. FF at full clock is 358.5 us for 336.0 before: +22.5 for the forecast's +15, and part 3 is all of the difference, so parts 4 and 5 together came out as forecast. In part 5 the sizes held: 15.8 and 3.8 us for the filter's float32 layers (18 forecast), 13.2 for seven sums (17 forecast, though seven times its 2.6 are 18).

**The base is the larger error in the time.** All terms came from core 4 of one execution that was the slowest core and itself 10.0 us over its median. On core 4 the sum was even too small (-37.5 for -31). On the mean of cores the Hyena stretch had 4 us less to win, since before it was 381 us long and not 385. And carrying -31 over from the profiled execution to the median assumed that the changed kernel would run as far over its own median. The lists of spans tell that it doesn't. In the 28 runs of the kernel before that the experiments' ratios count, the mean span of the eight cores was 1869.4 to 1886.9 us, 1880.9 on average; in the execution that the forecast was built on it was 1889.5, 8.6 over. In the 17 such runs of the changed kernel it was 1862.6 on average, 18.3 less. With FF at full clock the sum on the mean is 24 + 22.5 - 69 - 5.5 = -28, and without those 8.6 us -19, beside -18. The chips of these runs differ by up to 6 us for the same kernel, so this holds to that much.

**Cores 0 and 1** in this execution lost some 24 and 33 us in the feed-forward at a granted clock of 0.80. None of the eight profiles of the experiments with casts out of the feed-forward repeats it (0.97 to 1.00 over 450 to 640 on every core), nor does TensorE wait there on these two cores (0.6 us in all). Why those two were held back stays open. It explains the slowest core of the profile shown, not the ratio.

**Casts.** The prediction and the text ahead of it say that casts 5 to 8 left the feed-forward; there were three, 5 to 7. The sum used the counts of casts behind the feed-forward, 14 and 17, and doesn't change.

## What to carry to other kernels

When two queues share the DMA engines, compare their packet sizes before their bandwidth. A large rewrite of the engines' work gave 15.6 us by itself; 8 KB rows, seven casts moved and half of `w_out` issued earlier gave some 108 more on top of it. The two belong together: the rewrite had shortened the engines' path to D = 196, and DMA hid that until its rows and its order were changed. Cost a moved load by what it then stands beside, not by its bytes, and check each relaxed stage for the next wait in line; here it stood 11 us behind. Take the terms of a sum from all cores, or from a median execution, when the metric is the slowest core.

## What the runs showed of the hardware

Queues alternate by packet at each size seen: q1 and q0 moved 1,291 and 1,293 packets with 1 KB rows on q1, 955 and 954 with 2 KB, 417 and 446 with 8 KB rows. GpSimd issued 27 casts of 1.4 MB in 21 us and then stood 347 us before the next, with all work behind it on its stream; in `long_rows`, with casts ahead of these still under way, it stood 42 us behind eight (core 5). Busy shares don't show this; the row says only "issue".
